# Order of TensorE's work in the first attention of a two-block network: weighted sums ahead of the modulation chunk

### What is the reference?

```python
mod_lat = silu_c @ w_ada[l] + b_ada[l]          # shift, scale, gate; l = 0 and 1
mod_ctx = silu_cc @ w_ada[l] + b_ada[l]
...
def _attend(q, k, v):
    s = jnp.einsum('bqkgd,bskd->bkgqs', q, k).astype(jnp.float32) * ATTN_SCALE
    p = jax.nn.softmax(s, axis=-1).astype(v.dtype)
    return jnp.einsum('bkgqs,bskd->bqkgd', p, v)
...
y_b = o_lat.swapaxes(0, 1).reshape(B_, S, B_WIDTH) * jax.nn.silu(bz)       # queries: latent, keys: all 512
...
y_b_c = o_ctx * jax.nn.silu(bz_c)                                         # layer 0 only: queries and keys: context
x = x + gt[:, None] * (jnp.concatenate([y_a, y_b, y_c], axis=-1) @ w_out)
```

### What does the change do?

The weighted sums get a stage of their own, made directly after the heads (and what may stand between) and ahead of the modulation chunk; the late stage keeps only the gate on VectorE.

```diff
@@ attend_step @@
+            if kind == "weigh":
+                st.pe = lambda e: what.pe_late(e, n)
+                return
             if kind == "late":
-                st.pe = lambda e: what.pe_late(e, n)
                 st.act = lambda e: what.late(e, "act", n)
                 st.dve = lambda e: what.late(e, "dve", n)
                 return
@@ the loop over the steps @@
                 attend_step(f"attn{l}_heads", "heads", at, j)
                 if j in between:
                     between[j]()
+                attend_step(f"attn{l}_weigh", "weigh", at, j)
                 if l == 0 and j < mod.steps:
                     attend_step(f"attn{l}_chunk", "chunk", mod, j)
                 if l == 0 and j in (at.n, at.n + 1):
                     open_output((0,) if j == at.n else (1, 2, 3))
                 attend_step(f"attn{l}_late", "late", at, j)
```

### Where does the old version spend its time?

How to read it: one execution, slowest core, us unless ns; L and a number is a source line. 1 busy time by engine, 2 the same in 40 slices (tenths; PEclk the granted TensorE clock), 3 DMA queues, 4 the chain that set the end, 5 groups by cost and what they waited for, 6 DMA issues and landing times.

```text
span 1068.0 us, 18604 instructions
## 1 busy us (share of the span) xinstructions
PE 1059.3 (99%) x7388; PEld 911.8 (85%) x7388; DVE 746.9 (70%) x1274; ACT 599.0 (56%) x1021; POOL 142.3 (13%) x166
## 2 busy tenths in 40 slices
PE   9999999999999999999999999999999999999998
PEld 7887878656898999799999899899998798888886
DVE  5665565487555878868875887686777767777775
ACT  4532666544434567766565656555574556555464
POOL 0000010153110000623431100000022410000000
PEclk9999999999999999999999999999999999999999
DMA  9731121286613342056444364545542334544551
GB/s 384 321 140 64 74 79 40 89 287 219 223 53 119 125 156 86 2 198 228 157 168 138 139 227 168 197 160 196 180 175 98 141 119 157 198 175 186 212 184 52
DMA packets 25381, 168.69 MB, mean 158 GB/s; under 512 B 3280, under 2 KB 3536, under 8 KB 5456
## 3 DMA queue, kind: packets, MB, share of 16 engines
q1 hardware_dynamic: 25152, 167.25, 43.3%
q10 hardware_dynamic: 144, 0.26, 0.1%
HBM read 164.35 MB, written 1.05 MB: 155 GB/s over the span
## 4 chain that ended last, share of the span: by engine, by line
PE 97%; ACT 1%; DVE 1%; issue 0%; DVEq 0%; ACTq 0%
PE bank L438 19%; PE bank L440 18%; PE bank L439 18%; PE bank L444 15%; PE bank L445 8%; PE bank L1557 2%; PE bank L501 2%; PE bank L1721 2%; PE bank L1711 2%; PE bank L1701 1%; PE bank L1584 1%; PE bank L1575 1%; PE bank L453 1%; PE bank L2370 1%; PE bank L1402 1%; ACT TILE L1760 1%
## 5 line engine op out<-in xcount | busy, mean ns | idle before, releaser
L416 DVE TENSOR_TENSOR wlo<-raw,whi 128x1024 fp32r<-128x1024 f32 (+1 forms) x255 | 303.7, 1237 | 67.8 <-ACT whi L401 67.7
L438 PE MATMUL bank<-OPS,whi 128*128 128x256 f32 (+1 forms) x1012 | 320.1, 316 | 0.2
L440 PE MATMUL bank<-OPS,wlo 128*128 128x256 f32 (+1 forms) x1012 | 312.0, 308 | 0.0
L439 PE MATMUL bank<-OPS,whi 128*128 128x256 f32 (+1 forms) x1012 | 311.9, 308 | 0.0
L401 ACT ACTIVATE whi<-raw 128x1024 fp32r<-128x1024 f32 (+1 forms) x255 | 255.5, 1052 | 57.9 <-PE bank L440 55.4
L444 PE MATMUL bank<-OPS,whi 128*128 128x512 f32 x704 | 250.1, 399 | 0.2
L438 PEld LDWEIGHTS bank<-OPS,whi 128*128 128x128 f32 x1012 | 192.7, 190 | 17.1 <-issue 5.6
L440 PEld LDWEIGHTS bank<-OPS,wlo 128*128 128x128 f32 x1012 | 192.8, 191 | 9.8
L439 PEld LDWEIGHTS bank<-OPS,whi 128*128 128x128 f32 x1012 | 192.9, 191 | 9.6 <-issue 1.2
L445 PE MATMUL bank<-OPS,wlo 128*128 128x256 f32 x704 | 197.7, 281 | 0.0
L444 PEld LDWEIGHTS bank<-OPS,whi 128*128 128x128 f32 x704 | 132.3, 188 | 32.9 <-DVE FIRST L2599 0.8
(11 more groups left out here) (294 smaller groups left out, 1299.2 us busy)
## 6 DMA issues: line engine op xcount, KB each, us to landing
raw<-in_stream SPq DMA_DIRECT2D x143, 1024.0 KB, 4.9
PROJ<-in_stream SPq DMA_DIRECT2D x5, 1024.0 KB, 18.5
raw<-in_stream SPq DMA_DIRECT2D x4, 1056.0 KB, 8.5
PROJ<-PROJ SPq DMA_DIRECT2D x32, 64.0 KB, 3.7
FIRST<-in_first SPq DMA_DIRECT2D x1, 1248.0 KB, 5.5
C<-in_con SPq DMA_DIRECT2D x1, 1157.5 KB, 7.4
FIRST<-in_first SPq DMA_DIRECT2D x1, 1024.0 KB, 7.5
WST<-in_w_s SPq DMA_DIRECT2D x2, 256.0 KB, 7.8
```

The source lines that it names most:

```text
L416: nc.vector.tensor_tensor(c.w[1][:, part], c.raw[:, part], c.w[0][:, part].bitcast(F32), ALU.subtract).then_inc(*raises(c.lo[h]))
L438: nc.tensor.matmul(out, w[0], x[0], start=start, stop=False, skip_group_check=skip)
L439: nc.tensor.matmul(out, w[0], x[1], start=False, stop=False, skip_group_check=skip)
L440: return nc.tensor.matmul(out, w[1], x[0], start=False, stop=stop, skip_group_check=skip)
```

### How long did it take before?

| | before |
|---|---|
| median of 3 runs | 1070.15 us (1070.09 to 1070.32) |
| the profiled execution, own time | 1069.82 us |
| its span | 1068.0 us |
| TensorE matmul (PE) busy | 1059.3 us, 99% |
| TensorE weight load (PEld) busy | 911.8 us, 85% |
| VectorE (DVE) busy | 746.9 us, 70% |
| ScalarE (ACT) busy | 599.0 us, 56% |
| GpSimd (POOL) busy | 142.3 us, 13% |
| share of the chain that ended last | PE 97%, ACT 1%, DVE 1% |

### What was expected?

The prediction took TensorE to bound the first half's attention. Delayed exponentials add 0.5 us in one step and 0.1 us in the others, so 1070.15 + 0.6 = 1070.75 us, range 1069.3 to 1072.2.

### Did it help?

Run time stayed within half a per cent, up by 0.18%.

| | before | after |
|---|---|---|
| median | 1070.15 us (1069.87 to 1070.55, 19 runs) | 1072.17 us (1071.74 to 1072.70, 19 runs) |
| ratio | | 1.0018, 95% interval 1.0012 to 1.0024 |
| profiled execution's span | 1068.0 us | 1070.4 us |
| TensorE matmul busy | 1059.3 us | 1061.0 us |

The change costs 2.02 us. From the page after, busy time of each engine: VectorE, ScalarE and GpSimd have as much to do as before, TensorE with the same 7388 matmuls 1.7 us more.

What follows compares the result with a forecast made beforehand.

Steps and rivals of the forecast that it cites:

- the mechanism that it was argued from: In the first half's attention, VectorE's later copy of the chunk's rows delays maxima and exponentials, costing TensorE 0.6 us in sum.
- TensorE bounds the attention, with three waits on exponentials: First half's attention: TensorE busy 9.64 of 10 us, VectorE 9.39; waits on ScalarE's exponentials total 0.7 us and stay.
- The change adds and removes no work on TensorE; only sums and chunk trade places: Per attention step: same TensorE work; sums 1.0 us earlier, chunk about 0.5 us later, twice that with sixteen matmuls.
- Nobody hurries for the sums, and the turned copies that they read are early enough: Attention steps: the pair's gate queues one step later, so earlier sums release nothing; their turned copies come from the step before.
- The later row copy delays maxima and exponentials: VectorE's queue: later row copy pushes back gate, splits and maxima; 0.5 us once at 226.84, perhaps 0.1 us in other steps.
- At the end the last sums still follow the opening of the output product: End of the attention: the last weighted sums still come after the output product's opening; no cost given.
- The way to the other side: Attention's score banks: exponentials end their holds, giving back the 0.7 us of waits at no cost, for 1069.45 us.

### Why was the prediction right in its direction and range and wrong in its sum?

The prediction was 1070.75 us, 0.6 us slower than before, from 1069.3 to 1072.2 us; measured were 1072.17 us, 2.02 us slower. The loss is more than three times the forecast one and lies 0.03 us inside the range. The direction came out as forecast, but the mechanism that it was argued from makes at most 0.17 us of the loss, so direction and range both held by luck.

The main cause of the outcome is at the end of the attention: with the order changed only from step 15 of the attention's 21 steps on, the kernel took 1.32 us more than before. About 0.92 us of it is one wait of TensorE in step 16: the weighted sums wait for VectorE to empty the bank that they write, and VectorE does that only after a copy that waits for the chunk, now last in its step. With the old order put back in step 15 alone the wait was gone and the loss fell from 2.02 to 1.25 us. The second cause is that TensorE changes more often between weights of different shape: 0.15 us a time, visible in steps 8, 10, 12 and 14 (0.59 us by the shifts of the scores), and 0.33 us for two further changes at the end. The remaining 0.17 us stand in step 4, where one such change and later exponentials coincide. 0.92 + 0.59 + 0.33 + 0.17 = 2.01 us.

Point by point ("turns" are transposes on TensorE, the "row copy" is VectorE's copy of the chunk's results in odd steps, the "row turns" are their transposes in even steps, the "gate" is VectorE's product that reads the weighted sums):

- **TensorE bounds the attention, with three waits on exponentials.** Right, and the three waits stayed at 0.7 us, in the same steps 6, 10 and 14.
- **The change adds and removes no work on TensorE; only sums and chunk trade places.** Wrong, and the first failed step. The matmuls are the same, but the row turns are part of the chunk's stage, and moved away from the turned probabilities with it. Four and four turns of weights 128*128 take 1.02 us side by side and 0.59 + 0.59 us with the weighted sums of weights 128*64 between them. With the row turns put back beside the turned probabilities, the 0.74 us lost from step 4 to step 15 fell to 0.14, and the kernel took 1.54 us more than before instead of 2.02. The timeline before could have told of it: eight sums of one group take 0.59 us and sixteen 1.02, so a group has 0.15 to 0.16 us that do not grow with its length. The Trainium skill, TensorEngine Tiling (Array Packing), Key Properties, says that changing the tiling mode, and not just the tile, drains TensorE. By that rule each change between 64*128, 128*128, 128*64 and 128*32 weights would cost a drain. The trace agrees: each further change cost 0.15 us, in step 8 with one more pause of 0.17 us in the weight loads, and row turns followed by the output product's matmuls (both 128*128) show no such cost (in step 16 before, 0.35 us from the start of the row turns to the next matmul, against 0.53 us where the chunk follows them). That it is a drain, and not another cost of the change, no run here shows.
- **Nobody hurries for the sums, and the turned copies that they read are early enough.** Both right: the sums' earlier end released nothing, and they never waited for the copies. But the copies are only one of the two things the sums wait for. The other is the output bank. Two banks take turns, so each is freed by the gate of the block two before, and in odd steps this gate stands in VectorE's queue behind the row copy, which waits for the chunk. The change set the chunk last, so the bank now comes free later by a group of sums. In steps 5 to 15 a whole group of scores and the turns stand between and cover it. In step 16 there are no scores, and the sums waited until 263.62 us where the turns let them start at 262.70. This second failed step is the dearest: the prediction looked for what the sums release and for one of their inputs, and not for who frees what they write.
- **The later row copy delays maxima and exponentials, 0.5 us once (for the scores of step 7) and 0.1 us elsewhere.** The mechanism exists; the term was mis-sized and put in the wrong place. With the new order in the odd steps 1 to 13 alone, so that only the row copies come later, the kernel took 1069.90 us against 1069.92, and its trace shows one loss of 0.14 to 0.16 us, in step 5: the maxima of step 4 began behind a row copy and a split. In step 7, where 0.5 us were expected, the scores came no later than the shift they already had. In the changed kernel VectorE's row copy in step 5 began 1.28 us later than before, 0.6 us more than TensorE's own shift, but the split behind it (L1091) took 0.91 us instead of 1.53 and ended 0.65 us later, the shift of TensorE alone. In both it ended some 0.55 us after GpSimd had ended its normalizing. The rows are below. The Trainium skill, SBUF — State Buffer, section SBUF: two separate sides, describes one pair of ports that VectorE's operations on two SBUF inputs and GpSimd share by an exclusive lock, the loser waiting; that fits both traces, though no run here took the normalizing away.
- **At the end the last sums still follow the opening of the output product.** True of block 15 alone. The sums of block 14 now stand ahead of the opening and those of 15 behind it: 0.59 + 0.59 us where sixteen matmuls took 1.03.

VectorE's split in step 5 and GpSimd's normalizing, before:

```profile
221.97 2.04 POOL L1781 TENSOR_TENSOR TILE<-TILE,STAT 128x512 f32<-128x512 f32 x2 [2.92 <-DVE STAT L1772]
...
223.03 1.53 DVE L1091 TENSOR_TENSOR OPS<-PROJ,OPS 128x512 fp32r<-128x512 f32 x1
```

and after:

```profile
222.63 2.04 POOL L1781 TENSOR_TENSOR TILE<-TILE,STAT 128x512 f32<-128x512 f32 x2 [2.33 <-DVE STAT L1772]
...
223.50 0.69 DVE L1251 COPY PROJ<-bank 128x512 f32<-128x512 f32 x1 [0.63 <-PE bank L501]
...
224.30 0.91 DVE L1091 TENSOR_TENSOR OPS<-PROJ,OPS 128x512 fp32r<-128x512 f32 x1
```

The normalizing ends at 224.01 before and 224.67 after; the split ends at 224.56 and 225.21. The later start of VectorE's split fell inside GpSimd's operation and cost nothing here.

The way to the other side that the prediction named, the exponentials' holds ending for 0.7 us of gain, did not occur. The holds stayed at 0.7 us in the changed kernel, and with the row turns put back beside the turned probabilities and the old order from step 15 on, the kernel took 1070.08 us against 1070.01.

### What carries over to other kernels?

When two groups on a full TensorE trade places, write down for each not only who waits for its result but who must free what it writes, and follow that through every in-order queue; then look at the last steps of the loop, where the work that covered the chain has run out. Count the changes of weight shape along TensorE's order before and after: here each further one cost 0.15 us, with no wait for another engine in the trace, only a pause of 0.17 us in the weight loads. And a busy engine's slack has to be read together with what its next instruction shares with another engine.

### What did the runs show of the hardware?

- A sequence of matmuls of one weight shape on this kernel's TensorE has a part of 0.15 to 0.16 us that is paid once, also where the sequence is made of two different groups: 0.59 us for eight weighted sums and 1.02 for sixteen, 1.02 us for two groups of four turns side by side and 1.18 when parted, at a granted clock of 1.00 in both. The weight loads pause 0.17 us before each of the parted groups and not between the two groups of turns side by side.
- VectorE's split, a tensor operation on two SBUF operands that here meets GpSimd's normalizing, took 1.53 us, and 0.91 us when it began 0.6 us later against the normalizing; it ended 0.54 to 0.55 us after GpSimd in both.
